# The gate branch's input products in 512-column form, over two PSUM banks a slab

## What was changed

For slabs 4 to 7 TensorE multiplies each high weight tile once with 512 columns (high and low activations side by side) and each low weight tile with 256. A slab takes a pair of banks: gate slab i takes `pp[i]`, that is banks 2i and 2i+1, one for each 128 features, with hi\*hi and lo\*hi in the left half of a bank and hi\*lo in the right. ScalarE copies the right halves to `gg`, VectorE adds the left halves, and a second VectorE operation applies the norm's factor. Slab 5 so uses banks 2 and 3, and waits for what was last in bank 3 to be emptied. The two small VectorE operations on `PSB` (bank 7) move ahead of the last taps, because slab 7 now takes that bank; slab 7 waits for them.

```diff
+        if S_G <= s < S_RI:
+            b = 2 * (s - S_G)
+            banks.append(b)
+            before.append(last.get(b + 1))
+            last[b] = last[b + 1] = g
+            continue
...
             pre(S_RI)
+            def gate_cross(i):
+                e.wait_ge(group_done, GROUP_OF[(S_G + i, 0)] + 1)
+                e.activation(gg[:, 2 * i:2 * i + 2, :], pp[i][:, :, SEQ:2 * SEQ], ACT.Copy).then_inc(g_cross, 1)
+            gate_cross(0)
+            gate_cross(1)
             xa_parts(S_G - 1)
             for s in range(S_G, S_RI):
                 if s == S_G + 2:
                     pre(s + 3)
                 i = s - S_G
-                e.wait_ge(bank_free["dve"], s + 1)
+                if i > 1:
+                    gate_cross(i)
+                e.wait_ge(g_scaled, i + 1)
                 e.activation(gg[:, 2 * i:2 * i + 2, :], gg[:, 2 * i:2 * i + 2, :], ACT.Gelu_apprx_tanh).then_inc(g_ready, 1)
...
                 pre(s + 4)
+            e.wait_ge(row_T, 1)
+            e.tensor_scalar(rstd_half[:, :], PSB[:, 0:2], 0.5, None, ALU.mult)
+            e.tensor_copy(rstd_sq[:, :], PSB[:, 0:2]).then_inc(rstd2_ready, 1)
             taps(S_G - 1)
             for s in range(S_G, S_RI):
                 i = s - S_G
-                normed(GROUP_OF[(s, 0)], gg[:, 2 * i:2 * i + 2, :])
-                if i == 0:
-                    e.wait_ge(row_T, 1)
-                    e.tensor_scalar(rstd_half[:, :], PSB[:, 0:2], 0.5, None, ALU.mult)
-                    e.tensor_copy(rstd_sq[:, :], PSB[:, 0:2]).then_inc(rstd2_ready, 1)
+                halves, dst = pp[i], gg[:, 2 * i:2 * i + 2, :]
+                e.wait_ge(g_cross, i + 1)
+                e.tensor_tensor(dst, halves[:, :, 0:SEQ], dst, ALU.add).then_inc(bank_free["dve"], 1)
+                e.wait_ge(bank_free["dve"], s + 1)
+                e.tensor_tensor(dst, dst, bc2(rstd_bc[:, :], 2), ALU.mult).then_inc(g_scaled, 1)
                 if s == S_G + 1:
                     pre(s + 3)
...
+                if s == S_RI - 1:
+                    e.wait_ge(rstd2_ready, 1)
...
+                    elif S_G <= s < S_RI:
+                        ins = feature_pairs(pp[s - S_G], slot, at, ACT0)
```

More of the change, by code:

```diff
@@ L409, in program @@
         xa_ready, xa_hi, xa_lo = sem("xa_ready"), sem("xa_hi"), sem("xa_lo")
-        g_ready = sem("g_ready")
+        g_cross, g_scaled, g_ready = sem("g_cross"), sem("g_scaled"), sem("g_ready")
         t_ready, sqt_ready, ya_ready, ya_hi, ya_lo = (
```

## The program it belongs to

```python
h = rmsnorm(x, norm1_g[l])
u = jnp.einsum('bsd,de->bse', h, w_in[l])
x_rnn, g_rnn, q, k, v, g_br = jnp.split(u, list(cuts), axis=-1)
xa = causal_dwconv(x_rnn, conv_w[l], conv_b[l])
ya = rg_lru(xa, w_r[l], b_r[l], w_i[l], b_i[l], lru_lambda[l]) * jax.nn.gelu(g_rnn)
```

## The kernel as it stood

| what | before |
|---|---|
| median of three runs | 792.92 us (792.73 to 792.99) |
| profiled execution, its own time | 792.87 us |
| its span in the profile | 791.0 us |
| TensorE busy | 782.6 us, 99% of the span |
| VectorE busy | 592.8 us, 75% |
| ScalarE busy | 454.3 us, 57% |
| chain that ended last | TensorE 95%, ScalarE 2%, VectorE 1%, DMA 1%, issue 1% |
| copy of one half of two banks, ScalarE, 128x512 (feed-forward) | 598 ns mean of 44 |
| addition of the other half, VectorE, 128x512 (feed-forward) | 688 ns mean of 44 |
| low part of a slab, VectorE, 128x2048 | 2298 ns mean of 129 |
| granted TensorE clock | 0.999 of full speed |

### Profiler output for the unedited kernel

One profiled execution on the slowest core, in us unless ns is written; L12 is line 12 of the kernel. 1 busy time (PEld: TensorE's weight loads), 2 busy tenths in 40 slices (PEclk: granted clock), 3 DMA queues, 4 the chain that ended last, 5 costly groups with the idle time before them and its releaser, 6 DMA issues.

```text
span 791.0 us, 11269 instructions
## 1 busy us (share of the span) xinstructions
PE 782.6 (99%) x4246; PEld 669.3 (85%) x4246; DVE 592.8 (75%) x729; ACT 454.3 (57%) x597; POOL 46.0 (6%) x64
## 2 busy tenths in 40 slices
PE   9999999999999999999999999999999999999997
PEld 9998888888888888888888897778788888888886
DVE  6986897666578998778887867687788666666664
ACT  7679765676345654444545758756455545354444
POOL 0220331000000000000000041130000000000000
PEclk9999999999999999999999999999999999999999
DMA  8745555443545454554544562443435545454521
GB/s 327 245 173 193 195 181 213 157 160 140 179 160 213 154 207 172 200 204 179 199 172 159 179 215 76 158 159 147 155 145 220 211 161 199 172 208 168 208 106 53
DMA packets 21860, 140.85 MB, mean 178 GB/s; under 512 B 3394, under 2 KB 3522, under 8 KB 5826
## 3 DMA queue, kind: packets, MB, share of 16 engines
q1 hardware_dynamic: 21682, 140.13, 49.1%
q10 hardware_dynamic: 144, 0.26, 0.1%
HBM read 139.33 MB, written 1.05 MB: 177 GB/s over the span
## 4 chain that ended last, share of the span: by engine, by line
PE 95%; ACT 2%; DVE 1%; DMA 1%; issue 1%; SPq 0%; ACTq 0%
PE pp L1662 24%; PE pp L1620 18%; PE pp L1624 17%; PE pp L1623 17%; PE pp L1664 12%; PE pp L1804 1%; DMA first<-in_first 1%; PE pp L1829 1%; PE pp L1816 1%; PE pp L1870 0%; PE pp L1716 0%; PE pp L1744 0%; PE pp L1728 0%; ACT whi L652 0%; PE pp L1736 0%
## 5 line engine op out<-in xcount | busy, mean ns | idle before, releaser
L1007 DVE TENSOR_TENSOR wlo<-raw,whi 128x2048 fp32r<-128x2048 f32 x129 | 296.2, 2298 | 84.7 <-ACT whi L545 84.0
L545 ACT ACTIVATE whi<-raw 128x2048 fp32r<-128x2048 f32 x129 | 246.4, 1910 | 97.0 <-PE pp L1624 81.2
L1662 PE MATMUL pp<-ahilo,whi 128*128 128x512 f32 x832 | 261.9, 396 | 0.1
L1664 PEld LDWEIGHTS pp<-ahilo,wlo 128*128 128x128 f32 x832 | 156.3, 188 | 36.7
L1664 PE MATMUL pp<-ahilo,wlo 128*128 128x256 f32 x832 | 163.5, 278 | 0.0
L1620 PE MATMUL pp<-whi,ahilo 128*128 128x512 f32 (+1 forms) x336 | 133.9, 399 | 0.2 <-ACT first L773 0.2
L1624 PE MATMUL pp<-whi,ahilo 128*128 128x512 f32 (+1 forms) x336 | 130.5, 388 | 0.0
L1623 PE MATMUL pp<-wlo,ahilo 128*128 128x512 f32 (+1 forms) x336 | 130.4, 388 | 0.0
L1662 PEld LDWEIGHTS pp<-ahilo,whi 128*128 128x128 f32 x832 | 128.3, 189 | 2.0 <-DVE wlo L1007 0.3
L812 ACT ACTIVATE qk<-pp 128x512 f32<-128x512 f32 x44 | 26.3, 598 | 118.6 <-PE pp L1664 118.6
L1620 PE MATMUL pp<-whi,ahi 128*128 128x512 f32 (+1 forms) x218 | 85.1, 390 | 0.0
(11 more groups left out here) (255 smaller groups left out, 828.7 us busy)
## 6 DMA issues: line engine op xcount, KB each, us to landing
raw<-in_slabs SPq DMA_DIRECT2D x125, 1024.0 KB, 4.8
raw<-in_slabs SPq DMA_DIRECT2D x2, 832.0 KB, 4.4
first<-in_first SPq DMA_DIRECT2D x2, 768.0 KB, 7.8
first<-in_first SPq DMA_DIRECT2D x3, 384.0 KB, 5.0
raw<-in_slabs SPq DMA_DIRECT2D x2, 512.0 KB, 10.3
raw<-in_slabs SPq DMA_DIRECT2D x1, 768.0 KB, 4.1
out<-gg SPq DMA_DIRECT2D x3, 256.0 KB, 2.1
xa<-in_final_norm_g SPq DMA_DIRECT2D x1, 512.0 KB, 6.4
```

The source lines that it names most:

```text
L545: e.activation(whi[slot][:, :], raw[slot][:, :], ACT.Copy).then_inc(hi_ready, 1)
L1007: e.tensor_tensor(wlo[slot][:, :], raw[slot][:, :], whi[slot][:, :].bitcast(f32), ALU.subtract).then_inc(lo_ready, 1)
L1662: e.matmul(out[:, m, :], w[m][0], act[:, k, :], start=k == 0, stop=False, skip_group_check=True)
L1664: ins = e.matmul(out[:, m, 0:SEQ], w[m][1], act[:, k, 0:SEQ], start=False, stop=k == KD - 1, skip_group_check=True)
```

## On the chip

New time over old: 1.004, so close to no change.

The changed kernel takes 795.62 us (median of six runs, 795.32 to 797.55) against 792.95 us before in the same sitting: a ratio of 1.004, 95% interval 1.003 to 1.005. The profiled execution took 795.69 us with a span of 793.9 us, where it was 791.0.

A forecast was written before the change was run, and what follows sets the result against it. The prediction took TensorE, 95% of the chain that ended last, to bound the kernel where the change acts. It summed 792.9 - 0.8 + 2.5 + 0.5 = 795.1 us, range 794.0 to 796.4.

The forecast's parts named there:

- The gain: TensorE, gate slabs 4 to 7: the 512 plus 256 form saves 0.0125 us a tile, 0.8 us for four slabs.
- The wait for bank 3: Gate slab 5: TensorE stands about 2.5 us until VectorE empties slab 3 from bank 3 at 38.00 to 38.68 us.
- The wait at slab 8: Slab 8's fifth group: TensorE waits an estimated 0.5 us, as ScalarE starts emptying about 1.3 us later.
- The way to the other side: Bank 3 emptied before slab 4 ends, or wait made up later: only shorter matmuls remain, 792.1 us; faster given 0.07.

## Review

### Why the prediction was right, and where its picture was not

**The main cause.** The change made the kernel 2.67 us slower (795.62 against 792.95) because TensorE, which before ran this stage without a gap, now stops twice in it: 2.44 us before the second gate slab, until VectorE has emptied slab 3 out of bank 3 (VectorE reaches it at 38.00 us, as before), and 0.81 us in slab 8, until ScalarE has worked off the longer way of the last gate slab. The shorter matmuls give back 0.7 us. In this stage, from slab 4 to the q strips, TensorE so takes 31.64 us instead of 28.90. With the bank pairs in another order and the last two gelus behind slab 8's tanh both stops were gone, and the kernel took 793.05 us.

**The gain, forecast as 0.8 us: right.** It came from the distances of matmuls in the trace before: three 256-column matmuls at 0.12 us each against 0.3475 us for a tile in the wide form (one matmul of 512 columns and one of 256). The rows shown with the forecast give 0.70 us for two tiles, 0.35 a tile, and so 0.6 us in all; over sixteen tiles of the same loop, from 299.84 to 305.42 us, a tile takes 0.349 us, which gives 0.7. With the change's wide matmuls alone, without the copy and the addition and without a wait, the kernel took 0.69 us less than before, and the four slabs 0.72 us less.

**The wait for bank 3, forecast as 2.5 us: right in size.** TensorE could have gone on at 36.38 and did so at 38.82. The forecast rested on the order of VectorE's work, which the change leaves alone ahead of that point, and the emptying indeed began at 38.00 us in both traces.

**The wait at slab 8, forecast as 0.5 us: right in kind, too small.** The forecast said that the copy and the addition put ScalarE's tanh, which empties slab 8's banks, about 1.3 us later against TensorE. That held: the first tanh came 1.46 us after slab 8's first matmul before the change (55.21 against 53.75) and 2.82 us after it with the change (58.44 against 55.62), 1.36 us later. Too small was what the forecast made of it, an estimate without a row: by its own figures, 1.3 less 0.5, it left about 0.8 us of room in front of the fifth group of slab 8, which waits for the first group's bank. The changed kernel shows that bank ready for TensorE 0.87 us after the first tanh began (59.31 against 58.44). By the same 0.87 us it was ready before at 56.08, an estimate, and TensorE came to it at 56.63: the room was 0.55 us, and 1.36 less 0.55 is the stop of 0.81. Slab 8 took 0.94 us longer, the rest being a slower start behind the stop (0.22 us to the second matmul instead of 0.12). That 0.94 in place of 0.5 is most of why the loss came out at 2.67 us and not at the forecast 2.2, still within the range.

**What the forecast did not have: the clock.** Two of the six runs took 797.12 and 797.55 us, above the forecast's range up to 796.4, at a mean granted clock of 0.996 and 0.997 where the others had 0.999; the last section shows the cost of such a fall in two other kernels. That the median of six lies in the range is in part luck: with the last two gelus moved, and the same first stop, three runs of seven had the lower clock, and with the other bank order four of five.

**The way to the other side: wrong.** The prediction said that with bank 3 free in time only the shorter matmuls would remain, at 792.1 us. With the second gate slab moved to banks that nothing holds, the kernel took 796.42 us, 795.05 at best: slab 8 started 2.7 us sooner and waited 2.77 us instead of 0.65. The two waits do not add. In both TensorE runs ahead of ScalarE and VectorE: with the other bank order the chain that ended last lies on these two alone for at least the last 7.9 us before slab 8 goes on. By the lowest runs the other bank order alone gained 0.27 us, the later gelus alone 0.73, both together 2.62; measured against the kernel before in each sitting, about 0, 0.4 and 2.3. To read the first wait as worth 2.5 us was right for the sum as it stood, since it is the one that ended first, and wrong as a statement of what removing it would bring.

**What the form is worth when nothing waits for a bank.** Even with both stops gone, the kernel is no faster than before (ratio 1.0002, 0.9992 to 1.0011). VectorE has four more operations of 0.69 us in a stretch where it had 1.81 us of idle time in front of its last gate operation, and it stands 0.78 us for one of ScalarE's copies. So the low part of slab 10 begins at 62.77 us instead of 61.19, and TensorE waits 0.77 us for it, the size of the whole gain. Without the copies and additions it began at 60.52, and that wait was gone. In front of it VectorE also works about 4.4 us on small operations for the recurrence (`sp`, 128x8), before the change too; no run moved them. TensorE's busy share reads 99% before and after, and its idle time, 8.4 us of the span before and 11.0 after, is lost in the rounding. The Trainium skill, in "Trainium Kernel Development and Optimization", section "Performance Expectations", calls matmul busy time a bad metric for how close a kernel is to roofline, because matmuls are pipelined. The traces agree so far that the busy time, 782.6 us before and 782.9 after, does not show that the matmuls became 0.7 us shorter.

### What to carry to other kernels

Before a product is spread over more banks or evacuated in more steps, look up when each bank it now wants is emptied, and follow the evacuating engines in their own program order up to the next thing that TensorE needs from them. A wait on TensorE that ends early in a stage can hide a second one of nearly the same length behind it, so what a wait costs and what its removal brings are two numbers: here 2.44 us, and about nothing until the second was removed too. Measure the second number with both removed. A gain of 0.2 us a slab on TensorE was bought here with 0.6 us of ScalarE and 0.7 us of VectorE a slab, and those two had no such room in this stage.

### What the runs showed of the hardware

After a stop of 2.3 to 2.8 us TensorE sometimes went on at half the clock, at once or about half a microsecond later. Busy time by stretch in two of the experiments' kernels (stretch: length, PE, PEld, DVE, ACT, POOL busy with counts, granted clock, DMA share, GB/s); first the one with the other bank order, around its wait in slab 8:

```profile
55.90:58.70 2.80, 0.07 (x1) 0.00 (x0) 2.77 (x3) 1.37 (x4) 0.00 (x0) 1.00 0.27 114
58.70:62.80 4.10, 4.06 (x21) 4.06 (x22) 3.55 (x18) 4.10 (x8) 0.00 (x0) 0.58 0.53 180
62.80:66.00 3.20, 3.20 (x18) 2.71 (x18) 3.03 (x8) 3.17 (x9) 0.00 (x0) 1.00 0.23 97
```

and the one with the gelus moved, behind its wait at slab 5:

```profile
38.70:42.20 3.50, 3.50 (x11) 2.98 (x12) 3.33 (x7) 3.29 (x4) 0.49 (x2) 0.53 0.84 300
42.20:46.00 3.80, 3.80 (x24) 3.36 (x23) 3.80 (x7) 0.00 (x0) 2.74 (x1) 1.00 0.27 71
```

A mean clock of 0.53 or 0.58 means that most of the stretch ran at the lower level, 1.2 GHz; in the first, matmuls of 256 columns followed one another at 0.21 us instead of 0.12. The price was 1.45 us in the first (second half of slab 8: 4.46 us against 3.01 in the changed kernel's trace) and 1.53 in the second (slab 5 to slab 8: 18.33 against 16.80). The changed kernel's own profiled execution, with the same stop at slab 5, kept 2.4 GHz. So a stop of this length costs its own time, and in some executions about 1.5 us more. Two of six runs of the changed kernel, four of five with the other bank order and three of seven with the gelus moved show a longer time at a lower mean clock; only the two above were traced, so for the other runs the same cause is inferred. Neither kernel without these stops (both edits, or no copy and addition) had a spread above 0.6 us. Why one execution falls to the lower clock and another does not stays open.

The rows also priced the wide form: a 256-column matmul follows another of its kind at 120 ns, and a 512 and a 256 take about 349 ns together, so that the wide form saves about 11 ns a tile. The Trainium skill, "TensorE: Matmul & The Clock Gate", section "Wait — 56ns, not 53.3ns?", gives N / 2.4 GHz plus about 2.5 ns from one start to the next. By that an estimate is 109 ns for 256 columns and a saving of only 2.5 ns a tile. The trace differs, and the run without copy and addition bears the trace out, at 0.69 us for 64 tiles, 10.8 ns a tile.
